# Gate weights in two column halves, level masks in two buffers, and tail weights loaded during the inversion and the scan

### Which function is being tuned?

```python
def reference(x, ..., peer_u, peer_v):            # x: 1 x 512 x 1024, float32
    p = rms_norm(x, norm1_w) @ w_in
    p_rw, q_down, kv_down, k_pe_raw, g_a, g_b = jnp.split(p, offs, axis=-1)
    y_a = rwkv7_branch(p_rw, ...)                 # 8 heads of 64, a recurrence over the tokens
    y_b = mla_branch(q_down, kv_down, ...)        # 8 heads, causal softmax attention
    mixed = jax.nn.sigmoid(g_a) * y_a + jax.nn.sigmoid(g_b) * y_b
    h = x + mixed @ w_out
    return h + peer_ffn(rms_norm(h, norm2_w), peer_w_query, peer_sub_keys, peer_u, peer_v)

# rwkv7_branch, one step per token
    sa = jnp.einsum("bhvk,bhk->bhv", state, -kk_t)
    state = (state * w_t[:, :, None, :] + sa[..., None] * (kk_t * a_t)[:, :, None, :]
             + v_t[..., None] * k_t[:, :, None, :])
    y_t = jnp.einsum("bhvk,bhk->bhv", state, r_t)

# peer_ffn, for each token and each of 8 heads
    sc = einsum(query, sub_keys)                  # 2 x 128 scores
    best_s, best_pos = top_16_of_the_sums_of_two_top_16s(sc)
    act = gelu(x_blk . peer_u[idx])               # 16,384 experts of 1,024
    y += softmax(best_s) * act * peer_v[idx]
```

### What does the change do?

The gate weights (1024 x 2048) are stored as two column halves of eight pieces. The eight pieces of the first half are multiplied inside the inversion, at steps 5, 7, 9, 10, 13, 16, 18 and 20, where six filler products stood; the second half is multiplied in the scan. The masked matrices of the inversion's five levels are kept in two buffers in place of five, and a level's mask is applied when the level two before it is done. The places that this frees take the weights of the tail earlier: branch outputs, output projection, and the query weights in quarters (before: halves), the sub-keys in two parts. The first twelve row buffers of the gather (before: ten) do not wait for the last queries. The light windows have an order of loads of their own in the same manner. The diff, cut to its core:

```diff
-    AabT, A_level = k.view(98, [NPR, C]), [k.view(kb, [NPR, C]) for kb in (8, 40, 106, 122, 154.25)]
+    AabT, A_ring = k.view(98, [NPR, C]), [k.view(kb, [NPR, C]) for kb in (8, 40)]
...
-    GATE_PIECES = {8: (1, 1, 0, 0, 0, 2, 2, 0), 6: (1, 1, 0, 0, 3, 0), 2: (3, 3, 2, 2, 2, 2), 4: (2, 2, 3, 3)}[NCH]
+    GATE_PIECES = {8: (1, 0, 0, 0, 0, 0, 0, 0), 6: (2, 0, 0, 0, 0, 0), 4: (2, 1, 0, 0), 2: (2, 1)}[NCH]
+    FIRST_GATE_STEPS = (5, 7, 9, 10, 13, 16, 18, 20)
...
+        def rest_of_heavy():
+            gate_load(4)
+            gate_load(5)
+            sp.wait_ge(at_ready, RT)
+            gate_load(2)
+            gate_load(3)
+            sp.wait_ge(mla_pe, MLA_PE["down_sums"])
+            gate_load(6)
+            gate_load(7)
+            up_loads()
+            sp.wait_ge(bB_done, GR)
+            gate_load(KT)
+            gate_load(KT + 1)
+            sp.wait_ge(gate_done, 2)
+            gate_load(KT + 4)
+            gate_load(KT + 5)
             sp.wait_ge(mla_pe, MLA_PE["qpe_up"])
+            gate_load(KT + 2)
+            gate_load(KT + 3)
+            sp.wait_ge(gate_done, 4)
+            gate_load(KT + 6)
+            gate_load(KT + 7)
+            sp.wait_ge(gate_done, 6)
+            branch_load(w_b, "mla_w_o", 0, w_b_ld)
+            branch_load(w_b, "mla_w_o", 1, w_b_ld)
+            sp.wait_ge(x_done, 4 * GR)
+            token_loads()
+            sp.wait_ge(level_ready, GR * NLV)
+            branch_load(w_a, "rw_w_o", 0, w_a_ld)
+            branch_load(w_a, "rw_w_o", 1, w_a_ld)
+            sp.wait_ge(v_done, TT)
+            out_load(2)
+            out_load(3)
+            sp.wait_ge(gate_done, 8)
+            branch_load(w_b, "mla_w_o", 2, w_b_ld)
+            branch_load(w_b, "mla_w_o", 3, w_b_ld)
             sp.wait_ge(x_done, 5 * GR)
...
+            sp.wait_ge(m_out, GR + NX)
+            branch_load(w_a, "rw_w_o", 2, w_a_ld)
+            branch_load(w_a, "rw_w_o", 3, w_a_ld)
+            out_load(0)
+            out_load(1)
+            for f in (4, 6):
+                sp.wait_ge(gate_done, KT + f - 2)
+                out_load(f)
+                out_load(f + 1)
+            sp.wait_ge(s_scored, PAIRS)
+            query_load(1, 0)
+            query_load(1, 1)
+            sp.wait_ge(gate_done, KT + 6)
+            query_load(0, 0)
+            query_load(0, 1)
+            sp.wait_ge(gate_done, 2 * KT)
+            query_load(0, 2)
+            query_load(0, 3)
             sp.wait_ge(o_done, PAIRS)
...
+            keys_load(0)
+            keys_load(1)
+            last_queries()
...
-        def keep_busy(bank_, cols):
-
-            pe.matmul(ps[:, bank_, 0:cols], ident, k.const("chunk_start")[:, 0:cols], start=True, stop=True)
+        def gate_piece(n):
+
+            side, f = divmod(n, KT)
+            pe.wait_ge(gate_ld[n // 2], 32)
+            if n == 0:
+                pe.wait_ge(KV_out, GR)
+                pe.wait_ge(own_x_ready, 1)
+            if n == KT:
+                pe.wait_ge(k_ready, PAIRS)
+            for b in range(2):
+                last = pe.matmul(ps[HALF[b], 7 - side], xo[:, f], w_gate[n][:, b * T:(b + 1) * T], start=f == 0, stop=f == KT - 1)
+            last.then_inc(gate_done, 1)
...
-            if n in (9, 10):
-                keep_busy(4, T)
-            if n == 13:
-                keep_busy(7, T)
-            if n in (18, 20, 21):
-                pe.wait_ge(k_ready, PAIRS)
-                keep_busy(4, T)
+            if n in FIRST_GATE_STEPS:
+                gate_piece(FIRST_GATE_STEPS.index(n))
...
-            crossed_sides(0, A_level[level], Tm, g * GP, g * GP, from_home=False).then_inc(x_done, 1)
+            crossed_sides(0, A_ring[level % 2], Tm, g * GP, g * GP, from_home=False).then_inc(x_done, 1)
...
-        pieces = iter(range(2 * KT))
+        pieces = iter(range(KT, 2 * KT))
...
+        def mask_level(level, g):
+
+            dst = A_ring[level % 2]
+            pool.tensor_tensor(group(dst, g), group(AabT, g), level_mask(f"level{LEVELS[1 + level]}_t", slice(0, P), GP), ALU.mult).then_inc(level_ready, 1)
...
+        for level in range(2, NLV):
+            for g in range(GR):
+                pool.wait_ge(x_done, (level - 2) * GR + g + 1)
+                mask_level(level, g)
...
-    early = [k.view(kb, [2 * D]) for kb in (0, 8, 56, 64, 72, 80, 98, 138, 154.25, 178.25)]
-    rows = early + [k.view(kb, [2 * D]) for kb in (106, 122, 90, 162.25, 114, 146.25, 130, 186.25, 170.25)]
+    early = (0, 8, 56, 64, 72, 80, 98, 138, 122, 178.25, 154.25, 106)
+    rows = [k.view(kb, [2 * D]) for kb in early + (90, 162.25, 114, 146.25, 130, 186.25, 170.25)]
...
-            if j == len(early):
-                pool.wait_ge(q_done, HL)
+            if len(early) <= j < NROWS - 1 and (j - len(early)) % 2 == 0:
+                pool.wait_ge(q_done, (j - len(early)) // 2 + 2)
```

More of the change, by code:

```diff
@@ L11 @@
 from contextlib import ExitStack
+from itertools import islice
 import numpy as np
@@ L363, in branch_load, with gate_load, beside_light, beside_heavy @@
             sp.dma_start(weights[j], io[name][j * P:(j + 1) * P, :]).then_inc(loaded, 16)
[L365 to L378, removed]
+        def gate_load(n):
+            sp.dma_start(w_gate[n], io["w_gate"][n]).then_inc(gate_ld[n // 2], 16)
+        def beside_light(n):
+            if 3 <= n < 3 + KT:
+                gate_load(n - 3)
+            if n == 11:
+                gate_load(KT)
+            if n == 13:
+                sp.wait_ge(own_x_ready, 1)
+                gate_load(KT + 1)
+            if n == 14:
+                sp.wait_ge(sq_ready, KT)
+                gate_load(KT + 4)
+            if n == 15:
+                sp.wait_ge(rope_ready, 2)
+                gate_load(KT + 5)
+            if n == 16:
+                sp.wait_ge(total_ready, 1)
+                gate_load(KT + 6)
+            if n == 17:
+                gate_load(KT + 7)
+        def beside_heavy(n):
+            if n in (7, 9):
+                sp.wait_ge(total_ready, 1)
+                gate_load((n - 7) // 2)
         x_load(0)
@@ L407, in _, with query_load, keys_load, out_load @@
                 sp.dma_start(g2b[0:32], io["rw_g2"][P:160, :]).then_inc(lora_ld, 16)
[L409 to L422, removed]
+        def query_load(l, quarter):
+            half, part_ = divmod(quarter, 2)
+            sp.dma_start(k.w_q[l][half][part_], io["w_q"][l, half][:, 2 * part_:2 * part_ + 2]).then_inc(k.w_q_ld[l], 16)
+        def keys_load(part_):
+            own_ = slice(part_ * PH, (part_ + 1) * PH)
+            sp.dma_start(k.subk[:, own_], io["sub_keysT"][:, own_]).then_inc(k.subk_ld, 16)
+        def out_load(f):
+            sp.dma_start(w_out[f], io["w_out"][f * P:(f + 1) * P, :]).then_inc(w_out_ld[f // 2], 16)
         def token_loads():
@@ L471, in rest_of_late @@
[L471 to L510, removed]
@@ new lines, in token_loads, with up_loads, last_queries @@
+            sp.dma_start(k.x_own, io["x_own"]).then_inc(up_ld, 16)
+        def up_loads():
+            sp.wait_ge(KV_done, GR)
+            sp.dma_start(w_uqn, io["w_uq_nope"]).then_inc(up_ld, 16)
+            sp.wait_ge(RV_done, GR)
+            sp.dma_start(w_uqp, io["w_uq_pe"]).then_inc(up_ld, 16)
+            sp.wait_ge(mla_dve, MLA_DVE["kpe"])
+            for i in range(1, PAIRS):
+                sp.dma_start(kpe[QUARTER[i]], kpe[rope]).then_inc(kpe_spread, 16)
+        def last_queries():
+            sp.wait_ge(s_out, LAST)
+            query_load(1, 2)
+            if not light:
+                query_load(1, 3)
+            sp.wait_ge(s_done, LAST)
+            query_load(2, 0)
+            if not light:
+                query_load(2, 1)
+            sp.wait_ge(r_done, LAST)
+            query_load(2, 2)
+            if not light:
+                query_load(2, 3)
+            sp.wait_ge(r_out, LAST)
+            query_load(3, 0)
+            if not light:
+                query_load(3, 1)
+            sp.wait_ge(sa_done, NCH)
+            query_load(3, 2)
+            if not light:
+                query_load(3, 3)
@@ new lines, in rest_of_light @@
+        def rest_of_light():
+            gate_load(KT + 2)
[7 more added lines that the diff above has]
+            branch_load(w_b, "mla_w_o", 3, w_b_ld)
+            for j in range(2):
+                sp.wait_ge(gate_done, j + 1)
+                branch_load(w_a, "rw_w_o", j, w_a_ld)
+            sp.wait_ge(mla_pe, MLA_PE["qpe_up"])
+            out_load(0)
+            out_load(1)
+            for j in range(2, RT):
+                sp.wait_ge(gate_done, j + 1)
+                branch_load(w_a, "rw_w_o", j, w_a_ld)
+            sp.wait_ge(gate_done, 5)
+            out_load(2)
+            sp.wait_ge(level_ready, GR * NLV)
+            out_load(3)
+            sp.wait_ge(x_done, 4 * GR)
+            token_loads()
+            sp.wait_ge(gate_done, 6)
+            query_load(2, 1)
+            sp.wait_ge(v_done, TT)
+            out_load(4)
+            out_load(5)
```

(74 more changed lines are left out.)

101 lines of the change are left out of this document (26 added, 75 removed).

### What did one profiled run look like?

The page is one execution under the profiler, slowest core; times in us unless marked ns, Lnnn a source line. Parts: engine busy times, 40 slices in busy tenths (PEclk is TensorE's granted clock), DMA queues, the critical chain, the costliest instruction groups (busy, mean ns, idle before and its releaser), DMA issues.

```text
span 451.6 us, 8105 instructions; the slowest of 8 cores (425.6 to 451.6 us)
## 1 busy us (share of the span) xinstructions
PE 328.1 (73%) x3192; PEld 152.3 (34%) x3192; DVE 275.7 (61%) x655; ACT 134.8 (30%) x330; POOL 113.1 (25%) x135
## 2 busy tenths in 40 slices
PE   3698978799898799999687840675565566566675
PEld 1364644478575454544443420110100101011101
DVE  0578768967747475645226999994444454545563
ACT  0549796534676352114011231110000000000001
POOL 1572000001691000000000772373434334340000
PEclk9988999997999699999998895796658555565666
DMA  3934444213546214888999999999999999999993
GB/s 119 310 113 144 146 132 141 94 49 96 161 103 142 49 44 96 187 210 321 403 337 349 305 329 350 344 340 342 337 337 337 341 340 337 342 353 380 414 417 120
DMA packets 20854, 110.74 MB, mean 245 GB/s; under 512 B 2752, under 2 KB 4256, under 8 KB 10688
## 3 DMA queue, kind: packets, MB, share of 16 engines
q0 software_dynamic: 9504, 67.11, 41.9%
q1 hardware_dynamic: 10880, 42.73, 30.4%
q10 hardware_dynamic: 416, 0.21, 0.3%
HBM read 109.63 MB, written 0.26 MB: 243 GB/s over the span
## 4 chain that ended last, share of the span: by engine, by line
DMA 28%; DVE 21%; PE 21%; issue 8%; ACT 8%; another core or an unknown queue 5%; SPq 4%; POOL 3%; ACTq 0%; DVEq 0%
DMA arena<-in_peer_uv_dram,arena 21%; DMA arena<-in_sub_keysT_dram 5%; PE ps L910 3%; PE ps L703 3%; POOL arena L1983 3%; DMA consts<-in_consts_dram 2%; PE ps L1826 2%; DVE arena L1320 2%; ACT arena L1067 2%; PE ps L827 2%; PE ps L683 2%; SPq L357 1%; PE ps L771 1%; SPq L422 1%
## 5 line engine op out<-in xcount | busy, mean ns | idle before, releaser
L1826 PE MATMUL ps<-arena 128*64 128x512 f32 x256 | 104.8, 913 | 75.4 <-DVE arena L1951 75.4
L1958 DVE CUSTOM_DVE_ANT_0 arena<-arena 128x1024 f32<-128x1024 f32 x64 | 78.4, 1226 | 69.0 <-DMA arena<-in_peer_uv_dram,arena 68.8
L1983 POOL DMA_INDIRECT arena<-in_peer_uv_dram,arena x62 | 68.6, 1107 | 189.3 <-DVE arena L1907 111.4
L1826 PEld LDWEIGHTS ps<-arena 128*64 128x64 f32 x256 | 19.4, 182 | 160.8 <-issue 160.8
L1869 ACT ACTIVATE arena<-arena 128x1 f32<-128x1 f32 x64 | 13.0, 203 | 150.7 <-DVE arena L1958 150.7
L562 PE MATMUL ps<-arena 128*128 128x65 f16 (+2 forms) x408 | 40.3, 259 | 7.2 <-DVE arena L1320 7.2
L1697 POOL TENSOR_TENSOR arena<-arena,consts 128x384 f32<-128x384 f32 x20 | 20.0, 1035 | 78.9 <-PE ps L611 64.8
L562 PEld LDWEIGHTS ps<-arena 128*128 128x128 f16 (+1 forms) x408 | 26.2, 100 | 23.6 <-issue 7.4
L1320 DVE SCALAR_TENSOR_TENSOR arena<-arena 128x1024 f16<-128x1024 f32 (+1 forms) x18 | 21.5, 1193 | 9.3 <-ACT arena L1067 9.2
L703 PE MATMUL ps<-arena 64*64 64x64 f32 x864 | 19.1, 229 | 5.7 <-issue 3.0
L703 PEld LDWEIGHTS ps<-arena 64*64 64x64 f32 x864 | 16.0, 139 | 17.4 <-issue 13.0
(11 more groups left out here) (332 smaller groups left out, 487.7 us busy)
## 6 DMA issues: line engine op xcount, KB each, us to landing
arena<-in_w_in_dram SPq DMA_DIRECT2D x18, 512.0 KB, 4.7
arena<-in_w_gate_dram SPq DMA_DIRECT2D x16, 512.0 KB, 5.4
arena<-in_w_q_dram SPq DMA_DIRECT2D x8, 1024.0 KB, 24.6
arena<-in_w_out_dram SPq DMA_DIRECT2D x8, 512.0 KB, 12.2
arena<-in_mla_w_o_dram SPq DMA_DIRECT2D x4, 512.0 KB, 4.6
arena<-in_rw_w_o_dram SPq DMA_DIRECT2D x4, 512.0 KB, 7.1
arena<-in_xT_dram SPq DMA_DIRECT2D x4, 384.0 KB, 6.4
arena<-in_peer_uv_dram,arena POOLq DMA_INDIRECT x66, 44.0
```

The lines of the kernel that those rows point to most:

```text
L1826: last = pe.matmul(ps[HALF[b], 5 + b], weights[:, j % 4], rows[s][:, D + b * T:D + (b + 1) * T], start=False, stop=j == PICKS - 1)
L1958: dve.tensor_tensor_reduce(junk, rows[s][:, 0:D], xrep, 1.0, 0.0, ALU.mult, ALU.add, dots[:, j:j + 1]).then_inc(dot_done, 1)
L1983: pool.indirect_dma_start(rows[s], None, io["peer_uv"], bass.IndirectOffsetOnAxis(ap=index[:, j:j + 1], axis=0)).then_inc(row_ld[s], 16)
```

### What were the times without the change?

| | us |
|---|---|
| median of 3 runs | 453.8 |
| profiled execution: span of core 2, the slowest | 451.6 |
| spans of cores 0, 4, 6 | 448.2, 448.6, 446.9 |
| spans of cores 1, 5 | 439.6, 442.9 |
| spans of cores 3, 7 | 426.0, 425.6 |
| core 2, first scores of the expert search begin | 240.49 |
| core 2, busy: PE / DVE / ACT / POOL | 328.1 / 275.7 / 134.8 / 113.1 |

### What was expected?

The prediction took the fixed-byte gather of expert rows to set the end, movable mainly by starting it earlier. Its terms, 6 + 2.3 + 1.5 - 2, made about 8 us earlier: 446 us, range 437 to 456.

### What happened to the run time?

Run time went up by 0.56%.

The changed kernel takes 456.69 us (median of 20 runs, 454.13 to 465.02) where the kernel before takes 454.32 us (20 runs); the ratio is 1.0056, with a 95% interval from 1.0034 to 1.0079. It is 0.6% slower, where 446 us was forecast.

The account below looks back on a forecast made before the run.

Parts of the forecast that it names:

- the sum: Whole kernel: 6 + 2.3 + 1.5 - 2, about 8 us earlier for the gather and the end.
- Eight gate pieces out of the scan: Scan: eight of sixteen gate pieces leave, including five at its end and an estimated two to three before: minus 6 us.
- The earlier output weights and keys: Tail to first scores: output weights save 1.3 and about 1 us; half the keys loaded early saves about 1.5 us.
- The new waits: Inversion: gate pieces replace six filler products, time there stays about equal, with 2 us taken for new waits.
- the end follow the gather's beginning: Expert-row gather: bytes fixed, so the end moves only with when it can begin and the bytes still running beside it.
- masks just in time and gate pieces: Inversion, opposite case: waits for GpSimd masks or gate weights, 0.6 us on 20 steps, 12 us; slower by over 1%: 0.13.

### Why was the prediction wrong?

**The core that sets the time.** The prediction summed the gains on core 2, the slowest core of the one profiled execution, and took the sum for the kernel. That is the step that failed. In 44 of 47 runs of the kernel before, the slowest core was one of the two with 512 tokens, at 451.7 us on average, and core 2 at 449.2. So even a core 2 at zero could have won no more than what cores 0 and 4 left open. The view by core that was there before the prediction had cores 0 and 4 at 448.2 and 448.6 us beside core 2 at 451.6: a gain of 8 us on the kernel needed 4.6 and 5.0 us on them, and the sum had no term from their rows.

**The terms of the sum.** On the cores with 384 tokens they were about right. Eight gate pieces out of the scan, put at 6 us, brought 7.6 (39.9 to 32.3 us from the last inversion product to the scan's closing product, means over two profiled executions of either program on cores 2 and 6). The earlier output weights and keys, put at 2.3 and 1.5 us, brought 3.6 together (33.0 to 29.5 us from there to the first scores of the expert search). The new waits, put at 2 us, did not lengthen the inversion (47.0 and 46.7 us), but it began 1.8 us later. The scores began 9.7 us earlier, and these cores end 8.9 us earlier (449.2 to 440.3), as the prediction had the end follow the gather's beginning. On the cores with 512 tokens each gain was near nothing. The eight gate pieces brought 2.2 us (48.9 to 46.7): with eight chunks instead of six the pieces had been spread beside the steps of a chain that runs through VectorE. Putting fillers in their place, which kept the clock at 1.00 where it had fallen to 0.66, left the first scores at 263.99 us against 264.03. TensorE had waited there 0.5 to 0.8 us for the output weights and at most 1.2 us for the keys, and from the closing product to the scores it took 29.1 us after, 29.4 before. The loads moved, and from 252 to 264 us the transfer engines of core 0 stand idle.

**The waits in the inversion.** Set at 2 us of cost. On the cores with 512 tokens the inversion itself is no longer either (56.1 and 55.7 us on average), so masks just in time and gate pieces cost nothing there. But it starts 2.3 us later, at 132.5 instead of 130.2 us, which takes back the scan's gain.

**The main cause of the measured outcome** is that the two cores which set the time gained nothing by their own change and were slowed by that of the others, for a good part by the core beside (core 1 beside 0, core 5 beside 4: the partner). Cores 0 and 4 went from 451.7 to 454.4 us. With their old program kept and all others changed they took 454.8 us; with their old program and old neighbours, 451.9; with everything changed, 454.1. So beside changed neighbours their own change is worth -0.7 us, within the scatter, and the neighbours' change costs them 2.9 us. With only cores 1 and 5 changed it was 456.3 us (three runs, 454.4 to 458.0): the partner alone brings a loss.

The parts do not add, so this split holds for one order only. Beside old neighbours the same own change cost 8.5 us (460.4 against 451.9), and the neighbours' change then gave back 6.3. With the partner's old program left in place and the rest changed, cores 0 and 4 took 458.5 us, so the partner's change costs 4.4 us against their old program and saves 4.4 against their new one.

What the partner changed that could be felt next door is when it loads: 194 GB/s instead of 93 from 100 to 130 us, while core 0 builds the products ahead of the inversion, and 212 instead of 303 from 130 to 190, while the changed core 0 itself moves 137 GB/s (before 86). By the profiled executions a 512-token core with its old program was at the inversion's last product at 191.0 us beside changed neighbours and at 186.4 beside old ones; with its new program at 191.1 beside an old partner and at 188.2 with all changed. In the changed kernel this late start and the shorter scan cancel: the gather begins at 274.4 us (before 274.8). What these executions end later, 2.1 us, lies in the gather (171.7 against 170.1 us) and behind it (6.9 against 6.1), with single gathers from 168.5 to 172.9 us; whether the partner does that too stays open.

**The link between the two cores.** In the stages of small products, from 100 to 192 us, TensorE of the 512-token cores stood still 42 times for 1 us or more with no other engine to wait for (eight kernels), and each time this ended 1.2 to 1.6 us after a packet of 16,384 bytes of kind "instruction" had landed. These times add up to 3.2 us on a core with all cores old, 3.6 with all changed, 5.4 for old beside all changed and 7.4 for changed beside an old partner. So the old program stood 2.2 us longer for instructions where it was 4.6 us later by the inversion's end (191.0 against 186.4), and the changed one 3.8 us longer where it was 2.9 us later (191.1 against 188.2). That the instructions are late because of the partner's data transfers is the likely reading and is not isolated: no run changed the order of the partner's loads alone.

The Trainium skill, HBM Reference, section Specifications (TRN2), says that the two cores of a pair share one memory's bandwidth, about 716 GB/s. The traces agree as far as they go: before the change cores 0 and 1 together moved 405 and 267 GB/s from 285 to 400 us, 672 in sum. But in the stretches where cores 0 and 4 were slowed the pair moved less than that (from 100 to 130 us 337 GB/s with all changed and 274 for the old core 0 beside the changed partner, where it was 169 with all old), so a full memory is not what the rows there show.

**What stays open.** The lower granted clock ahead of the inversion (0.83 to 0.89 from 100 to 130 us in the changed program, 0.94 in the old one beside old neighbours) goes with the late start, and the traces do not say which comes first. Nor is it known why changing only the partners cost somewhat more (456.3) than changing all six neighbours (454.8; three runs against nine), or why the other four cores make about 2 us of difference beside a changed core 0 (460.4 against 458.5, four runs each), which its gather shows too (176.2 against 173.6 us).

### What carries over to other kernels?

When each core runs its own program, look at the slowest core over many runs, and work the sum out on every core within the forecast gain of it; one profiled execution can name the wrong one. A load that is moved earlier gains only where its landing ended a wait: on the cores with 384 tokens the earlier loads and the shorter scan gave 9 us together, on those with 512 it left 12 us of idle transfer engines. And a change to one core's program can be felt on the core beside it, here by 4.4 us either way: time the programs of a pair together, and try mixed versions (one core old, the other new) before judging either.

### What did the runs show of the hardware?

- Beside a changed neighbour, which moves 100 GB/s more from 100 to 130 us, a core with its old program, whose own transfers stayed at 73 GB/s, came later to the first inversion product: at 133.4 us (four profiled cores, 131.4 to 135.6) instead of 130.2 (128.8 to 132.4).
- Where TensorE works through small products, it can stand still for its own instructions: 42 of 42 idle times of 1 to 3.4 us with no other engine to wait for ended 1.2 to 1.6 us after an instruction packet had landed.
- The effects of the parts do not add. Spans of cores 0 and 4: 460.4 us (changed, all others old), 454.8 (old, all others changed), 454.1 (all changed), 451.9 (all old).
- With TensorE busy 2.20 of 6 us the granted clock fell from 1.00 to 0.78 and then 0.66, and a product of 1.04 us took 1.81; seven fillers kept it at 1.00. It was worth 1.3 us and cost 1.5.
